# One more pair of output tiles per layer by the seven-product block scheme, with its steps, sums and loads put in another order

**Profiler page.** One profiled execution on the slowest core, in us unless ns is written; L12 is line 12 of the kernel. 1 busy time (PEld: TensorE's weight loads), 2 busy tenths in 40 slices (PEclk: granted clock), 3 DMA queues, 4 the chain that ended last, 5 costly groups with the idle time before them and its releaser, 6 DMA issues.

```text
span 2530.6 us, 40237 instructions
## 1 busy us (share of the span) xinstructions
PE 2524.3 (100%) x14832; PEld 2117.6 (84%) x14832; DVE 1482.5 (59%) x2426; ACT 1038.6 (41%) x1584; POOL 1360.3 (54%) x1716
## 2 busy tenths in 40 slices
PE   9999999999999999999999999999999999999999
PEld 7888888889988888888888899888888888888887
DVE  7977766575462387777665755535654655422622
ACT  6221365643462332223655435534323566323421
POOL 6555545443455555555444435555666776655654
PEclk9999999999999999999999999999999999999999
DMA  7332343348734333233433586333333333432332
GB/s 256 107 97 94 100 121 112 97 150 201 166 100 133 108 125 99 92 99 100 111 113 100 177 186 160 103 121 108 117 100 125 100 94 98 141 99 92 100 93 106
DMA packets 92821, 303.96 MB, mean 120 GB/s; under 512 B 9168, under 2 KB 25296, under 8 KB 89616
## 3 DMA queue, kind: packets, MB, share of 16 engines
q1 hardware_dynamic: 76128, 271.60, 33.1%
q0 software_dynamic: 6912, 25.17, 5.7%
q10 hardware_dynamic: 9648, 5.36, 1.0%
HBM read 288.43 MB, written 16.81 MB: 121 GB/s over the span
## 4 chain that ended last, share of the span: by engine, by line
PE 100%; DVE 0%; ACT 0%; issue 0%; DVEq 0%
PE acc L1829 19%; PE acc L1831 19%; PE acc L1830 19%; PE sc L1831 6%; PE sc L1829 6%; PE sc L1830 6%; PE sc L2101 2%; PE sc L2100 2%; PE sc L2099 2%; PE acc L2101 1%; PE acc L2100 1%; PE acc L2099 1%; PE acc L1853 1%; PE sc L1853 1%; PE acc L1855 1%; PE acc L1859 1%
## 5 line engine op out<-in xcount | busy, mean ns | idle before, releaser
L673 POOL TENSOR_TENSOR WL<-raw,WH 128x256 fp32r<-128x256 f32 x1600 | 1268.9, 826 | 965.3 <-ACT WH L719 965.0
L1829 PE MATMUL acc<-XH,WH 128*128 128x512 f32 x2128 | 831.0, 390 | 0.0
L1830 PE MATMUL acc<-XL,WH 128*128 128x512 f32 x2128 | 828.4, 389 | 0.0
L1831 PE MATMUL acc<-XH,WL 128*128 128x512 f32 x2128 | 828.0, 389 | 0.0
L719 ACT ACTIVATE WH<-raw 128x1024 fp32r<-128x1024 f32 x402 | 424.1, 1058 | 915.9 <-PE acc L1831 652.9
L1829 PEld LDWEIGHTS acc<-XH,WH 128*128 128x128 f32 x2128 | 399.4, 188 | 87.2 <-issue 4.5
L1831 PEld LDWEIGHTS acc<-XH,WL 128*128 128x128 f32 x2128 | 399.4, 188 | 83.4
L1830 PEld LDWEIGHTS acc<-XL,WH 128*128 128x128 f32 x2128 | 399.4, 188 | 82.4
L1829 PE MATMUL sc<-XH,WH 128*128 128x512 f32 x640 | 249.0, 389 | 0.0
L1830 PE MATMUL sc<-XL,WH 128*128 128x512 f32 x640 | 249.0, 389 | 0.0
L1831 PE MATMUL sc<-XH,WL 128*128 128x512 f32 x640 | 249.0, 389 | 0.0
(11 more groups left out here) (355 smaller groups left out, 3763.7 us busy)
## 6 DMA issues: line engine op xcount, KB each, us to landing
raw<-in_w SPq DMA_DIRECT2D x422, 512.0 KB, 3.6
raw<-in_w POOLq DMA_DIRECT2D x30, 512.0 KB, 6.4
a<-in_w POOLq DMA_DIRECT2D x18, 512.0 KB, 5.7
a<-in_w SPq DMA_DIRECT2D x16, 512.0 KB, 7.5
h_spill<-H SPq DMA_DIRECT2D x8, 1024.0 KB, 6.1
H<-h_spill SPq DMA_DIRECT2D x8, 1024.0 KB, 6.7
a<-bias_band SPq DMA_DIRECT2D x16, 384.0 KB, 3.7
H<-in_x SPq DMA_DIRECT2D x5, 1024.0 KB, 8.4
```

Source lines behind the costliest of these rows:

```text
L673: part = pool.tensor_tensor(WL[:, c], raw[:, c], WH[:, c].bitcast(F), ALU.subtract)
L1829: pe.matmul(bank, WH[:, c], xh, start=first, stop=False)
L1830: pe.matmul(bank, WH[:, c], xl, start=False, stop=False)
L1831: return pe.matmul(bank, WL[:, c], xh, start=False, stop=last)
```

**Old kernel.**

| quantity | value |
|---|---|
| time, median of 3 runs (lowest, highest) | 2532.88 us (2532.2, 2533.02) |
| the profiled execution: its time, its span | 2532.62 us, 2530.6 us |
| TensorE matmul busy | 2524.3 us, 100% of the span |
| VectorE, ScalarE, GpSimd busy | 1482.5, 1038.6, 1360.3 us |
| granted TensorE clock, mean | 0.999 of full speed |
| mean DMA | 120 GB/s |

**Reference program.**

```python
D_MODEL = 2048
BATCH = 1
SEQ = 512
DEPTH = 2
...
W_CONV = D_MODEL // 2
...
W_MIX = W_CONV + W_ATT
...
def first_block(x, p, norm_g, w_in, conv_w, conv_b, cln_g, cln_b, sink, rel_bias,
              w_out, w_pe, pe_g, w_pg, final_g):
    ...
    h = x
    for i in range(DEPTH):
        ...
        h = h + jnp.concatenate([ya, yb], axis=-1) @ w_out[i]
        e = _rmsnorm(p[i] @ w_pe[i], pe_g[i])
        h = h + e * jax.nn.sigmoid(h @ w_pg[i])
    return _rmsnorm(h, final_g)
...
def reference(...):
    x = first_block(...)
    return second_block(x, ...)
```

**Patch.** The block scheme takes seven pairs and leaves only the first pair plain (`PLAIN` 4 to 2). The order of the steps at the start puts three pairs side by side; the banks become three x banks, v and z; the slot of a step is shifted three times. The second and third input sums are made in place in the four banks `CB` from the sum before, in the order that the steps want them, and reads of step banks lie between them. The low parts of the first four steps' weights move from VectorE to GpSimd. The residual's third and fourth megabytes are loaded behind two later steps. The first product after the steps waits for an earlier read.

```diff
-A_U, KV_U, Z_U, OUT_U, PE_U, PG_U = 48, 8, 32, 8, 4, 32
+A_U, KV_U, Z_U, OUT_U, PE_U, PG_U = 48, 8, 32, 4, 4, 32
...
-N_KV, N_Z, N_OUT, N_PG, LAYER_N = 24, 28, 44, 48, 64
+N_KV, N_Z, N_OUT, N_PG, LAYER_N = 24, 28, 44, 46, 62
...
-PLAIN = 4
+PLAIN = 2
 FOURS = (NT - PLAIN) // 2
 SKIP_U = 2 * (NT - PLAIN)
 HALF = S // 2
 
 STEPS_OF = (
-    ("p1", 0), ("p2", 0), ("p5", 0), ("p3", 0), ("p1", 1), ("p6", 0), ("p2", 1), ("p7", 0), ("p5", 1), ("p4", 0), ("p3", 1), ("p6", 1),
-    ("p1", 2), ("p7", 1), ("p2", 2), ("p5", 2), ("p4", 1), ("p3", 2), ("p6", 2),
+    ("p1", 0), ("p2", 0), ("p1", 1), ("p2", 1), ("p5", 0), ("p1", 2), ("p6", 0), ("p5", 1), ("p3", 0), ("p5", 2), ("p6", 1),
+    ("p2", 2), ("p7", 0), ("p3", 1), ("p4", 0), ("p7", 1), ("p6", 2), ("p3", 2), ("p4", 1),
     ("p1", 3), ("p7", 2), ("p2", 3), ("p5", 3), ("p4", 2), ("p3", 3), ("p6", 3),
-    ("p1", 4), ("p7", 3), ("p2", 4), ("p5", 4), ("p4", 3), ("p3", 4),
-    ("p1", 5), ("p6", 4), ("p3", 5), ("p5", 5), ("p7", 4), ("p6", 5), ("p4", 4), ("p7", 5), ("p2", 5), ("p4", 5))
+    ("p1", 4), ("p7", 3), ("p2", 4), ("p5", 4), ("p4", 3), ("p3", 4), ("p6", 4),
+    ("p1", 5), ("p7", 4), ("p2", 5), ("p5", 5), ("p4", 4), ("p3", 5),
+    ("p1", 6), ("p6", 5), ("p3", 6), ("p5", 6), ("p7", 5), ("p6", 6), ("p4", 5), ("p7", 6), ("p2", 6), ("p4", 6))
+SIDE_LOWS = [j for j, (kind, q) in enumerate(STEPS_OF) if kind == "p2" or j < RING]
...
-    return (j + (j >= 14) + (j >= 28)) % RING
+    return (j + (j >= 12) + (j >= 24) + (j >= 36)) % RING
...
-    return {"p2": "v", "p3": "v", "p5": "z"}.get(kind, "x%d" % (q % 2))
+    return {"p2": "v", "p3": "v", "p5": "z"}.get(kind, "x%d" % (q % 3))
...
-        S1B, S2B, S3B = VB, N, TR[0]
-        XB_OF = {"x0": SC[0], "v": SC[1], "z": G[0], "x1": G[1]}
-        PLACES = (("a0", a2, 2), ("b0", a2, 1), ("c0", a2, 0), ("b1", raw, 0), ("c1", raw, 1), ("a1", raw, 2), ("a2", raw, 3))
+        CB = (VB, N, TR[0], TR[1])
+        XB_OF = {"x0": G[0], "v": G[1], "x1": SC[0], "z": SC[1], "x2": VB}
+        PLACES = (("a1", a2, 2), ("b1", a2, 1), ("c1", a2, 0), ("a2", raw, 0), ("b0", raw, 1), ("c0", raw, 2), ("a0", raw, 3))
         PLACE = {name: buf[:, i * UW:(i + 1) * UW] for name, buf, i in PLACES}
...
+        def sum_made(ly, which, c):
+
+            return 16 * ly + (c + 1 if which == 1 else 4 + 6 * (c // 2) + {2: 1 + 2 * (c % 2), 4: 2 + 2 * (c % 2), 3: 5 + c % 2}[which])
+
+        def sum_split(ly, which, c):
+
+            return 12 * ly + (c + 1 if which == 1 else 4 + 4 * (c // 2) + {2: 1, 3: 3}[which] + c % 2)
+
...
-            if STEPS_OF[j][0] == "p2":
-                return side_low, ly * FOURS + STEPS_OF[j][1] + 1
-            return fast_low, ly * (FAST_N - FOURS) + sum(kind != "p2" for kind, _ in STEPS_OF[:j + 1])
+            side = sum(i in SIDE_LOWS for i in range(j + 1))
+            if j in SIDE_LOWS:
+                return side_low, ly * len(SIDE_LOWS) + side
...
                 pair_units(u0, OUT0 - RING, OUT0, skip)
-                pair_units(u0, OUT0, OUT0 + RING, skip)
+                sp.wait_ge(wl_ready, u0 + PE0)
+                sp.wait_ge(pv_done, ly * CT + CT)
+                load_place("a0", block_unit(ly, 0, 0, 0))
+                load_place("c0", block_unit(ly, 0, 1, 0))
                 sp.wait_ge(y_ready, ly * NT + NT)
                 for c in range(2):
                     if ly:
                         sp.wait_ge(h_out[c], ly * 16)
                     h_dma(c, False, ly == 0)
-                sp.wait_ge(pv_done, ly * CT + CT)
-                load_place("a0", block_unit(ly, 0, 0, 0))
-                load_place("c0", block_unit(ly, 0, 1, 0))
-                load_place("b0", block_unit(ly, 0, 1, 1))
-                sp.wait_ge(wl_ready, u0 + OUT0 + RING + 3)
                 load_place("a1", block_unit(ly, 1, 0, 0))
                 load_place("c1", block_unit(ly, 1, 1, 0))
+                load_place("b0", block_unit(ly, 0, 1, 1))
+                load_place("a2", block_unit(ly, 2, 0, 0))
                 load_place("b1", block_unit(ly, 1, 1, 1))
-                sp.wait_ge(wl_ready, u0 + PE0)
-                load_place("a2", block_unit(ly, 2, 0, 0))
-                sp.wait_ge(s4_low, 4 * ly + 4)
-                for c in range(2, 4):
-                    if ly:
-                        sp.wait_ge(h_out[c], ly * 16)
-                    h_dma(c, False, ly == 0)
                 for j, (kind, q) in enumerate(STEPS_OF):
                     if kind not in ("p2", "p4", "p7"):
                         continue
+                    if (kind, q) in (("p7", 0), ("p4", 1)):
+                        c = 2 if kind == "p7" else 3
+                        sp.wait_ge(s4_low, 4 * ly + 4)
+                        if ly:
+                            sp.wait_ge(h_out[c], ly * 16)
+                        h_dma(c, False, ly == 0)
                     sp.wait_ge(*low_made(ly, j))
...
-                for j, (kind, q) in enumerate(STEPS_OF):
-                    if kind == "p2":
-                        pool.wait_ge(fast_high, ly * FAST_N + j + 1)
-                        for k in range(LOW_PARTS):
-                            c = slice(fast_slot(j) * UW + k * UW // LOW_PARTS, fast_slot(j) * UW + (k + 1) * UW // LOW_PARTS)
-                            part = pool.tensor_tensor(WL[:, c], PLACE[place_of(kind, q)][:, k * UW // LOW_PARTS:(k + 1) * UW // LOW_PARTS],
-                                                      WH[:, c].bitcast(F), ALU.subtract)
-                        part.then_inc(side_low, 1)
+                def side_lows(j):
+                    pool.wait_ge(fast_high, ly * FAST_N + j + 1)
+                    for k in range(LOW_PARTS):
+                        c = slice(fast_slot(j) * UW + k * UW // LOW_PARTS, fast_slot(j) * UW + (k + 1) * UW // LOW_PARTS)
+                        part = pool.tensor_tensor(WL[:, c], PLACE[place_of(*STEPS_OF[j])][:, k * UW // LOW_PARTS:(k + 1) * UW // LOW_PARTS],
+                                                  WH[:, c].bitcast(F), ALU.subtract)
+                    part.then_inc(side_low, 1)
+
+                def next_sum(j):
+                    kind, q = STEPS_OF[j]
                     if kind not in ("p1", "p5", "p6", "p3"):
-                        continue
-
+                        return
                     pool.wait_ge(*low_made(ly, j))
                     row, col = {"p1": (0, 1), "p3": (0, 1), "p5": (1, 1), "p6": (1, 0)}[kind]
                     name = place_of(kind, q)
                     pool.dma_start(PLACE[name], w[block_unit(ly, q, row, col)], accum_op=ALU.add).then_inc(added_in[name], 16)
+
+                side_lows(0)
+                next_sum(0)
+                for j in range(1, RING):
+                    side_lows(j)
+                next_sum(2)
+                for j in range(RING, FAST_N):
+                    if j in SIDE_LOWS:
+                        side_lows(j)
+                    next_sum(j)
...
-                def comb_highs(c):
-                    n = 4 * (4 * ly + c)
-                    for which, count, bank in ((1, 2, S1B), (3, 3, S3B), (2, 4, S2B)):
-                        act.wait_ge(comb_ready, n + count)
-                        act.activation(sums_of(which, False)[:, 2 * c:2 * c + 2, :], two(bank), ACT.Copy).then_inc(comb_high, 1)
+                def comb_high_of(which, c):
+
+                    act.wait_ge(comb_ready, sum_made(ly, 4 if which == 2 else which, c))
+                    act.activation(sums_of(which, False)[:, 2 * c:2 * c + 2, :], two(CB[c]), ACT.Copy).then_inc(comb_high, 1)
+
+                def last_high(c):
+                    act.wait_ge(comb_ready, sum_made(ly, 4, c))
+                    act.activation(sums_of(4, False)[:, 2 * c:2 * c + 2, :], att_half(c, 0), ACT.Copy).then_inc(s4_high, 1)
 
                 def fast_prep(j):
                     kind, q = STEPS_OF[j]
                     act.wait_ge(*landed(ly, kind, q))
                     if slot_before(j) is None:
-                        act.wait_ge(w_used, u0 + (OUT0 + RING + fast_slot(j) + 1))
+                        act.wait_ge(w_used, u0 + (OUT0 + fast_slot(j) + 1))
                     else:
                         act.wait_ge(fast_used, ly * FAST_N + slot_before(j) + 1)
                     c = slice(fast_slot(j) * UW, (fast_slot(j) + 1) * UW)
                     act.activation(WH[:, c], PLACE[place_of(kind, q)], ACT.Copy).then_inc(fast_high, 1)
 
-                comb_highs(0)
-                prep(u0, OUT0)
-                prep(u0, OUT0 + 1)
-                comb_highs(1)
-                prep(u0, OUT0 + 2)
-                prep(u0, OUT0 + 3)
-                comb_highs(2)
-                comb_highs(3)
+                for c in range(4):
+                    comb_high_of(1, c)
                 fast_prep(0)
                 fast_prep(1)
-                for c in range(4):
-                    act.activation(sums_of(4, False)[:, 2 * c:2 * c + 2, :], att_half(c, 0), ACT.Copy).then_inc(s4_high, 1)
```

(143 more changed lines are left out.)

**Outcome.** The kernel now needs 0.91% more time.

| | before | after |
|---|---|---|
| time, median | 2532.91 us (2532.2 to 2533.02) | 2556.49 us (2553.03 to 2558.43) |
| ratio of after to before, 95% interval | | 1.0091, 1.0077 to 1.0104 |
| span of the profiled execution | 2530.6 us | 2551.2 us |
| TensorE matmul busy | 2524.3 us | 2525.6 us |
| mean granted clock, run by run | 0.999 (profiled execution) | 0.999, 0.998, 0.997, 0.998 |

The change makes the kernel 23.6 us slower. The profiled execution is the quickest of the four after it, 20.6 us above that of before.

The account below looks back on a forecast made before the run. TensorE, busy at the full clock, was taken to bound the kernel. Replaced plain pairs gave -1.8 us and late input sums +3.7 in a layer, +1.9, in both 3.8, so 2536.5 us; range 2529 to 2543.

Parts of the forecast that it names:

- TensorE sets the time, and the ceiling is 2529.3 us: Whole stage: TensorE is busy at full clock; seven steps for a plain pair remove 1.8 us a layer, 3.6 in all.
- The shorter lead of the input sums: Start of the steps: late input sums make TensorE wait 3.3 us before the third step and 0.4 before the fourth.
- the start of the sums: VectorE before the steps: sums start only at 538.99, sixteen passes of about 0.68 us end near 550.
- The sum itself: Both layers: -1.8 + 3.7 = +1.9 us in a layer, 3.8 in both, giving 2536.5 us.
- Later steps ask 1.65 us of VectorE in 2.87 and catch up: Steps after the fourth: VectorE needs 1.65 us in every 2.87, so it catches up and no further wait is counted.
- The other side: Fourth to eighth steps: VectorE's in-order queue holds them 2 us more in each layer, 2540.5 us; slower given 0.36.

**Why the prediction was wrong.**

**The main cause.** The kernel became 23.6 us slower (2532.9 to 2556.5) because TensorE waits for combined weights that come late in the new order of steps. Each link of a chain (low part on VectorE, adding DMA issued by GpSimd, copy by ScalarE, low part) makes one set of combined weights from the one before. Steps are counted from 0 here, in the order of `STEPS_OF`. At 554 to 557 us three DMAs, each adding 512 KB of weights into a place, go out together and take 6.9, 8.8 and 10.1 us to land. The second of them makes the weights of p6 of pair 0, only two steps behind p5 of pair 0 from which it is made, and is asked for first: ScalarE, in order, stands for it until 563.41, while the weights of p5 of pair 1 lie there from about 561 and are copied at 565.33; the next link of that chain, p6 of pair 1, starts later by that. p7 of pair 1 lies two steps behind p3 of pair 1 in the same way: its low part is made at 596.7, and the bank read behind it on VectorE holds step 14, due at 594.7, until 597.16. The steps took 22.9 us more than their 2.88 us each, in both layers together. Without the adding DMAs the same kernel took 2530.1 us; with them cut to an eighth of their bytes, everything else kept, 2530.2; with two pairs of neighbouring steps swapped (and one bank read moved with them), so that the links lie three steps apart, 2539.2.

**TensorE sets the time, and the ceiling is 2529.3 us.** Right. Seven steps of 2.87 us against 21.88 of the plain pair give 1.8 us a layer, and the kernels with no or short adding DMAs came to 2530.1 and 2530.2 us, 3.0 less than before on the same chip. The missing 0.6 would fit a transposing matmul of the second layer that waits 1.0 us in these and 1.1 in the change. Why it waits the profile does not show.

**The shorter lead of the input sums costs 3.7 us a layer, before the third and fourth of the steps.** Wrong. The first six steps of both layers start 2.87 to 2.88 us apart, with no wait. What failed here was the start of the sums: 538.99 is the second chunk's difference, the first row of a timeline that began at 540; the first chunk's was made at 534.56, 4.4 us before. In the changed kernel the differences start at 535.12 and the third step's weights are copied by 547.4, not 551.6, so that GpSimd has the third and fourth low parts ready at 554.1, when the fourth step wants its own at 554.9. The sum itself, 2532.9 and twice 1.9, gives 2536.7 and not 2536.5; nothing hangs on it.

**Later steps ask 1.65 us of VectorE in 2.87 and catch up.** Wrong, and this was the dear one: it counted VectorE's work but not what its low parts wait for, and nothing in the sum priced the way from one link of a chain of weights to the next. In the changed kernel p5 of pair 0 has its low part at 552.78 and p6 is due at 563.57, 10.8 us. Landing in 5.8 us as before, a copy (1.06) and a low part (1.22) ask 8.1, which would have fitted by 2.7. But GpSimd, busy with eight pieces of low part until 554.1, issued 1.8 us after the low part, and the landing took 8.8 us with three in flight: from low part to copy it was 10.6 us, and TensorE had the weights at 565.78. In the kernel before, the same link had 11.9 us and used 8.4; so the order took 1.1 us from it, and the later issue and slower landing 4.5 (1.5 and 3.0).

**The other side: VectorE's order holds further steps, 2540.5 us.** Half right. The order does hold TensorE: the waits before steps 9 and 14 are for bank reads that stand behind late low parts, and the low part of p5 of pair 1 began 2.2 us after its copy, behind low parts of input sums and a bank read that had piled up behind the low part of p6. With the two bank reads put first the kernel took 2550.9 us, still 17.8 over before: the wait before step 9 was gone, and at step 15 TensorE waited for the weights themselves. VectorE's amount of work was not it: without the adds it had as much and nothing waited.

**The clock.** Not in the prediction. In the first layer, after waits of 2.05, 1.00 and 2.75 us between 563.7 and 578.7 us, the granted clock was at its lower level, 1.2 GHz, for some 3.3 us, and step 9 took 4.34 us instead of 2.88. In the second layer, after 2.18, 1.00 and 2.62 us, it stayed at 2.4 GHz. The other three runs of the changed kernel have a mean clock of 0.997 and 0.998 and are 2.7 to 5.4 us longer than the profiled one, and 0.001 to 0.002 of 2556 us is 2.6 to 5.1 us, an estimate from rounded clocks. So the waits cost more than their own length, and, as far as these means show, not the same in each run; where in those runs the clock fell was not recorded.

The Trainium skill, "DMA: Bandwidth & Descriptors", section on rules for kernel authors, says that an accumulating DMA reads its destination and writes it later. The trace does not show the reads and writes apart, but its rates would fit that: from 556 to 563 us, four fifths of it adds, the DMA engines were full at 207 GB/s; from 583.03 to 586.00 they were as full, nine tenths of it plain loads, at 377.

**What to carry to other kernels.**

Where data of one step is made from data of another through a DMA, write down for each such pair how many steps lie between, and compare it with the whole way: low part, issue, landing with others in flight, copy, low part. When an order is packed at the start, issue its transfers in the order in which the in-order engine behind them asks for them; one that is asked for early and lands late holds those that have landed. An engine whose own work fits twice over can still hold the bottleneck, by standing before a wait; so ask of each queue what it waits for, not only how much it does.

**What the runs showed of the hardware.**

- Adding DMAs: 2.6 to 3.1 us to landing for 64 KB (medians of the two kernels with short adds), 5.7 to 5.9 for 512 KB (medians of the kernel before, 530 to 700 us), 6.9, 8.8 and 10.1 for three issued within 3 us of each other. Full engines moved 207 GB/s with mostly adds and 377 with nearly all plain loads.
- In the first layer of the changed kernel waits of 2.05, 1.00 and 2.75 us between 563.7 and 578.7 us were followed by some 3.3 us at the lower clock (0.50 from 578.7 to 581.8). In the second layer 2.18, 1.00 and 2.62 us were not (1.00). With two bank reads put first, a single wait of 2.23 us before step 6 of the first layer was followed by a step at 0.61 that took 4.47 us. So waits of much the same length were followed by either level.
- A low part of 128 x 1024 on VectorE takes 1.22 us as a rule. With one adding DMA issued earlier, one of them took 4.52 us; GpSimd's four pieces of low part beside it ended at 554.51, and it ended 1.1 us after them. In the kernel before one took 3.10 us from 580.70, and ended 1.1 us after four such pieces too (582.70). Others beside such pieces were not held (1.32 us from 551.46 in the changed kernel), so the cause is open.
